# Sums for the memory's output projection: VectorE or GpSimd

## The edit

The two functions that make the sums become usable by any engine. For mo, the weight sums of pairs 0 and 1 and the token sums for k = 0 and 1 leave VectorE's loop of units and are issued on GpSimd, behind its last causal mask of the mixer. There the weight sums wait for the last product of the query projection that reads the same place, and the token sums wait for the query projection's end and for their tokens. Each place and each operation stay the same; the token sums for k = 2 and 3 and the weight sums of pair 2 stay on VectorE.

```diff
-        def seven_token_sums(st, k):
+    def seven_token_sums(e, v, st, k):
 
             b11, b12, b21, b22 = [seven_source(st, j, c) for j in (k, 4 + k) for c in range(2)]
             t1, t2, t3, t4 = [seven_tokens(st, i, k) for i in (1, 2, 3, 4)]
             for j in (k, 4 + k):
                 for c in range(2):
                     for key in seven_keys(st, c, j):
                         e.wait_ge(*at(key))
             v.tensor_tensor(t1, b12, b11, ALU.subtract).then_inc(*e.step((st, "t", 1, k)))
             v.tensor_tensor(t3, b22, b12, ALU.subtract).then_inc(*e.step((st, "t", 3, k)))
             e.wait_ge(*at((st, "t", 1, k)))
             v.tensor_tensor(t2, b22, t1, ALU.subtract).then_inc(*e.step((st, "t", 2, k)))
             e.wait_ge(*at((st, "t", 2, k)))
             v.tensor_tensor(t4, b21, t2, ALU.subtract).then_inc(*e.step((st, "t", 4, k)))
-        def seven_weight_sums(st, p, used=None):
+    def seven_weight_sums(e, v, st, p, used=None):
...
@@ vector_program
             if u >= 2:
                 mem_turned(u - 2, *us[u - 2])
-            if u in (20, 24):
-                seven_weight_sums("mo", (u - 20) // 4)
-            if u >= 30:
-                seven_token_sums("mo", u - 30)
         mem_prob(len(us) - 1)
         mem_turned(len(us) - 2, *us[-2])
         mem_turned(len(us) - 1, *us[-1])
 
         for k in range(2, 4):
-            seven_token_sums("mo", k)
+            seven_token_sums(e, v, "mo", k)
@@ pool_program
             g.affine_select(out=d, in_=d, compare_op=ALU.is_ge, fill=NEG, base=0, pattern=[[-1, P]],
                                    channel_multiplier=1).then_inc(*e.step(("causal", t)))
+        for p in range(2):
+            seven_weight_sums(e, g, "mo", p, ("qm", "seven", 3 if p else 2, "p3"))
+        e.wait_ge(*at(("qm", "seven", 3, "p3")))
+        for k in range(2):
+            seven_token_sums(e, g, "mo", k)
         for b in range(2):
             e.wait_ge(*at(("mo ev", 3, 1, b)))
         g.memset(ub[:, :, 0:2], 0.0).then_inc(*e.step("up pads"))
```

More of the change, by code:

```diff
@@ L481, in tiles_of @@
         return range(CHUNKS[c][0] // P, (CHUNKS[c][0] + CHUNKS[c][1]) // P)
+    def seven_token_sums(e, v, st, k):
+        b11, b12, b21, b22 = [seven_source(st, j, c) for j in (k, 4 + k) for c in range(2)]
+        t1, t2, t3, t4 = [seven_tokens(st, i, k) for i in (1, 2, 3, 4)]
+        for j in (k, 4 + k):
+            for c in range(2):
+                for key in seven_keys(st, c, j):
+                    e.wait_ge(*at(key))
+        v.tensor_tensor(t1, b12, b11, ALU.subtract).then_inc(*e.step((st, "t", 1, k)))
+        v.tensor_tensor(t3, b22, b12, ALU.subtract).then_inc(*e.step((st, "t", 3, k)))
+        e.wait_ge(*at((st, "t", 1, k)))
+        v.tensor_tensor(t2, b22, t1, ALU.subtract).then_inc(*e.step((st, "t", 2, k)))
+        e.wait_ge(*at((st, "t", 2, k)))
+        v.tensor_tensor(t4, b21, t2, ALU.subtract).then_inc(*e.step((st, "t", 4, k)))
+    def seven_weight_sums(e, v, st, p, used=None):
+        w0 = ring.again(e, seven_name(st), 2 * p).rearrange("p (a b) -> p a b", b=256)
+        w1 = ring.again(e, seven_name(st), 2 * p + 1).rearrange("p (a b) -> p a b", b=256)
+        a11, a12, a21, a22 = w0[:, 0:2, :], w0[:, 2:4, :], w1[:, 0:2, :], w1[:, 2:4, :]
+        s1, s2, s3, s4 = [seven_weights(st, p, i) for i in range(4)]
+        e.wait_ge(*at(used))
+        v.tensor_tensor(s1, a21, a22, ALU.add).then_inc(*e.step((st, "s", p, 0)))
+        v.tensor_tensor(s3, a11, a21, ALU.subtract).then_inc(*e.step((st, "s", p, 2)))
+        e.wait_ge(*at((st, "s", p, 0)))
+        v.tensor_tensor(s2, s1, a11, ALU.subtract).then_inc(*e.step((st, "s", p, 1)))
+        e.wait_ge(*at((st, "s", p, 1)))
+        v.tensor_tensor(s4, a12, s2, ALU.subtract).then_inc(*e.step((st, "s", p, 3)))
     def tensor_program(raw):
@@ L1957, in residual @@
                     if p == 0:
-                        seven_weight_sums(st, 2, (st, "seven", 0, "p3"))
+                        seven_weight_sums(e, v, st, 2, (st, "seven", 0, "p3"))
                     for m in range(2 * p - 2, 2 * p):
@@ L2189, in first_block @@
             for k in range(2):
-                seven_token_sums(l, k)
-            seven_weight_sums(l, 0)
+                seven_token_sums(e, v, l, k)
+            seven_weight_sums(e, v, l, 0)
             e.wait_ge(*at((l, "gate vectors")))
@@ L2210, in first_block @@
             for k in range(2, 4):
-                seven_token_sums(l, k)
-            seven_weight_sums(l, 1)
+                seven_token_sums(e, v, l, k)
+            seven_weight_sums(e, v, l, 1)
             for m in range(6):
@@ L2466, in vector_program @@
             "memq", (c,), KD, x_of, lambda k, t0, tn: H3[:, k, t0:t0 + tn], lambda k, c: vec("norm_mem", k)))
-        seven_weight_sums("qm", 1)
+        seven_weight_sums(e, v, "qm", 1)
         for k in range(4):
-            seven_token_sums("qm", k)
-        seven_weight_sums("qm", 2)
+            seven_token_sums(e, v, "qm", k)
+        seven_weight_sums(e, v, "qm", 2)
         for p in range(1, 4):
@@ L2484, in vector_program @@
             if p == 1:
-                seven_weight_sums("qm", 3, ("qm", "seven", 1, "p3"))
+                seven_weight_sums(e, v, "qm", 3, ("qm", "seven", 1, "p3"))
             e.wait_ge(*at(("qm", "seven", p, "p4")))
```

## The computation

```python
def memory_attention(h, mem_n, w_mq, w_mkv, w_mo):
    Bn, S, D = h.shape
    q = (h @ w_mq).reshape(Bn, S, MEM_HEADS, MEM_HEAD_DIM)
    k, v = jnp.split(mem_n @ w_mkv, 2, axis=-1)
    ...
    s = jnp.einsum('bqhd,bkhd->bhqk', q, k).astype(jnp.float32) * (MEM_HEAD_DIM ** -0.5)
    p = jax.nn.softmax(s, axis=-1)
    o = jnp.einsum('bhqk,bkhd->bqhd', p, v.astype(jnp.float32)).astype(h.dtype).reshape(Bn, S, D)
    return o @ w_mo
```

## The kernel as it stood

| what | value |
|---|---|
| median time | 3626.06 us |
| profiled execution's own time | 3623.92 us |
| its span, first to last instruction | 3622.1 us |
| PE (TensorE) busy | 3446.2 us, 95% of the span |
| DVE (VectorE) busy | 1569.8 us, 43% |
| ACT (ScalarE) busy | 1007.4 us, 28% |
| POOL (GpSimd) busy | 73.5 us, 2% |
| granted TensorE clock, mean | 0.98 of full speed |
| one VectorE sum of 128x512 in the memory attention (lines 1879 to 1898) | 0.68 to 0.69 us |
| one GpSimd TENSOR_TENSOR of 128x512, mean of line 2699 | 1.251 us |

### Profiler output for the unedited kernel

How to read it: one execution, slowest core, us unless ns; L and a number is a source line. 1 busy time by engine, 2 the same in 40 slices (tenths; PEclk the granted TensorE clock), 3 DMA queues, 4 the chain that set the end, 5 groups by cost and what they waited for, 6 DMA issues and landing times.

```text
span 3622.1 us, 31111 instructions
## 1 busy us (share of the span) xinstructions
PE 3446.2 (95%) x12370; PEld 1816.9 (50%) x12370; DVE 1569.8 (43%) x2824; ACT 1007.4 (28%) x2125; POOL 73.5 (2%) x91
## 2 busy tenths in 40 slices
PE   7999999999999999999999999899889999999998
PEld 3556555555456445444566455664444444444443
DVE  2056191144056351542343463654345555253433
ACT  4244112002244011122688745531111000000001
POOL 0000000020000000100000000000000000000000
PEclk9999999999999999999999999899999999999999
DMA  5100121131000101111101002111001101111111
GB/s 206 56 6 13 57 87 61 53 108 38 26 7 13 34 32 47 41 45 40 41 24 36 27 21 70 48 46 48 24 18 40 47 35 45 42 42 42 40 41 64
DMA packets 49903, 163.72 MB, mean 45 GB/s; under 512 B 5296, under 2 KB 8624, under 8 KB 49085
## 3 DMA queue, kind: packets, MB, share of 16 engines
q1 hardware_dynamic: 44890, 145.82, 11.6%
q10 hardware_dynamic: 4868, 15.91, 1.3%
HBM read 157.46 MB, written 11.32 MB: 47 GB/s over the span
## 4 chain that ended last, share of the span: by engine, by line
PE 85%; DVE 7%; ACT 6%; issue 1%; SPq 1%; DMA 0%; POOL 0%; DVEq 0%; ACTq 0%; POOLq 0%
PE ps L520 34%; PE ps L1189 14%; PE ps L549 8%; PE ps L961 5%; PE ps L677 4%; PE ps L972 2%; ACT sb L1725 2%; PE ps L700 2%; PE ps L856 2%; PE ps L689 2%; PE ps L984 1%; PE ps L1039 1%; PE ps L1050 1%; PE ps L1138 1%; DVE sb L1998 1%
## 5 line engine op out<-in xcount | busy, mean ns | idle before, releaser
L520 PE MATMUL ps<-sb 128*128 128x512 f32 (+1 forms) x3088 | 1241.0, 563 | 14.0 <-ACT sb L1528 6.7
L520 PEld LDWEIGHTS ps<-sb 128*128 128x128 f32 x3088 | 589.1, 191 | 659.7 <-issue 634.8
L1248 ACT ACTIVATE sb<-ps 128x512 f32<-128x512 f32 (+10 forms) x709 | 350.4, 510 | 1516.9 <-PE ps L520 467.0
L1189 PE MATMUL ps<-sb 128*128 128x512 f32 x1232 | 531.6, 594 | 2.8 <-DVE sb L2604 2.8
L1189 PEld LDWEIGHTS ps<-sb 128*128 128x128 f32 x1232 | 234.5, 190 | 299.3 <-issue 293.9
L549 PE MATMUL ps<-sb 128*128 128x512 f32 x672 | 291.5, 594 | 2.4 <-ACT sb L1248 1.9
L961 PE MATMUL ps<-sb 128*128 128x512 f32 x512 | 232.5, 602 | 0.0
L549 PEld LDWEIGHTS ps<-sb 128*128 128x128 f32 x672 | 127.3, 190 | 163.5 <-issue 156.7
L1725 ACT ACTIVATE sb<-sb 128x384 int8<-128x384 f32 (+2 forms) x192 | 184.4, 962 | 1.0 <-DVE sb L2267 0.5
L1290 ACT ACTIVATE sb<-sb 128x512 f32<-128x512 f32 x128 | 74.6, 610 | 365.9 <-DVE sb L2551 122.5
L2134 DVE SCALAR_TENSOR_TENSOR sb<-sb 128x1310 f32<-128x1310 f32 (+1 forms) x120 | 161.7, 1426 | 0.0
(11 more groups left out here) (245 smaller groups left out, 3105.2 us busy)
## 6 DMA issues: line engine op xcount, KB each, us to landing
sb<-in_w_in SPq DMA_DIRECT2D x73, 512.0 KB, 3.3
sb<-in_w_ada SPq DMA_DIRECT2D x48, 512.0 KB, 4.4
sb<-in_w_up SPq DMA_DIRECT2D x44, 512.0 KB, 3.3
sb<-in_w_down SPq DMA_DIRECT2D x24, 384.0 KB, 3.0
sb<-in_w_out SPq DMA_DIRECT2D x16, 512.0 KB, 3.7
sb<-in_w_mkv SPq DMA_DIRECT2D x16, 512.0 KB, 3.3
rows_dram<-vec_dram ACTq DMA_DIRECT2D x1, 6906.0 KB
sb<-rows_dram ACTq DMA_DIRECT2D x6, 1024.0 KB, 5.5
```

What stands on the lines that cost most here:

```text
L520: ins = mm(ps[:, 0:tn], w[:, k, :], src(k, t0, tn), start=(k == 0), stop=(k == nk - 1))
L1189: ins = mm(ps[:, 0:512], stationary(k), moving(k), start=(first and k == 0), stop=(k == 3), skip_group_check=not first)
L1248: return act(out, in_, func, scale=scale)
```

## Forecast, written ahead of the run

It took VectorE's and TensorE's alternating work in the memory attention as the chain of waits; 15.9 us off, less 1 to 3 us of contention, gave 3612 us, range 3607 to 3619 us.

## Timing with the edit

New time over old: 0.9964, so close to no change.

The kernel after the change takes 3611.47 us (median of six runs, 3608.86 to 3614.76), against 3625.82 us for the kernel before in the same comparison: a ratio of 0.9964, 95% interval 0.9954 to 0.9974. That is 14.4 us less.

What follows compares the result with a forecast made beforehand.

Steps and rivals of the forecast that it cites:

- That VectorE and TensorE follow each other here, and the sums lie on the chain: Memory attention: in a group of four units VectorE's and TensorE's work alternate, both on the chain of waits; sixteen sums leave VectorE.
- 15.9 us off, as the groups of four units with sums in them shrink to ordinary ones and the value products regain their speed: Two weight groups shrink to 9.40 us, 3.9 and 4.1 us off; the last group loses 7.9 us of sums and slow products.
- That the gain stays, and GpSimd is early enough: TensorE runs unbroken into the output projection; GpSimd's eight token sums take 10 us, with some 15 us of slack.
- Contention of 1 to 3 us, as some twelve scalings stretched by up to 0.25 us: Beside busy GpSimd, VectorE's scalings (0.35 us, reading and writing SBUF) stretch, some twelve of them, giving back 1 to 3 us.
- The strongest way to the other side, all of VectorE's operations stretched: Beside GpSimd's 20 us of sums, TensorE's clock falls in up to four groups, 4 us each: 3626 us; slower had 0.03.
- a sum's 1.21 us instead of 0.68 as a stretch: Evidence for contention: a VectorE sum took 1.21 us instead of 0.68 beside a busy GpSimd.

## Looking back

### Why the time came out as it did

The main cause: before the change, sixteen sums stood in VectorE's program ahead of the copy that lets TensorE make the value products, so they lay on the chain of waits, and TensorE's clock fell behind the longer pauses. With the sums moved to GpSimd and cut to two columns each there, the memory attention took 76.11 us in place of 92.15, so the sums had cost 16.0 us there. Four sets of four sums took 2.53 us each on the timeline, 10.1 us. The value products behind them, at a lower clock, took 5.10, 5.28 and 6.56 us in place of 3.67, which is 5.9 us. The chain of waits of the kernel before shows the first set ahead of the copy (line 2500) and the slow products behind it (line 1138), and those behind the second set:

```profile
2617.33 0.60 DVE sb L1893
2617.93 0.60 DVE sb L1894
2618.53 0.61 DVE sb L1896
2619.17 0.69 DVE sb L1898
...
2620.65 0.34 DVE sb L2500
2621.13 5.10 PE ps L1138 x8
...
2634.42 5.28 PE ps L1138 x8
```

With the sums in full on GpSimd, contention (VectorE held up by GpSimd's operations) gave back 3.5 us: the memory attention took 79.61 us, and the kernel went from 3625.82 to 3611.47 us.

- *That VectorE and TensorE follow each other here, and the sums lie on the chain*: right. With the sums kept on VectorE but placed where it waits for TensorE anyway, the memory attention took 76.35 us. VectorE's load was the same; only its order changed. So the gain does not come from a second engine, and GpSimd was not needed for it.
- *15.9 us off, as the groups of four units with sums in them shrink to ordinary ones and the value products regain their speed*: right; 16.0 us without contention.
- *That the gain stays, and GpSimd is early enough*: right. The output projection's first 168 matmul instructions ran in one piece of 72.10 us before and after. GpSimd's last token sum ended at 2647.5 us of the span, 8.5 us before the projection began, and ten more microseconds of products come ahead of the first that uses the sums.
- *Contention of 1 to 3 us, as some twelve scalings stretched by up to 0.25 us*: this step failed, in kind and in size; contention cost 3.5 us. Six scalings of the probabilities were longer, by 0.15 to 1.1 us: one that meets a GpSimd sum is held until that sum is over and ends about 0.15 us later (0.50, 0.77, at worst 1.44 us instead of 0.35). These cost 1.8 us on the chain. The rest was not foreseen: TensorE's clock was 0.68 in the last value products, which took 5.37 us; without GpSimd's work they took 3.67 us at full clock, 1.7 us less. That they slow down with GpSimd's work is shown; that it comes about by the longer pauses of TensorE ahead of them is the likely reading.
- *The strongest way to the other side, all of VectorE's operations stretched*: it did not come. Copies and maxima, which read PSUM, kept their 0.41 us beside GpSimd.

The trace of the kernel before already had such waits, where the prediction read a sum's 1.21 us instead of 0.68 as a stretch. In the first layer VectorE's sums and GpSimd's additions took turns there (GpSimd's six additions from 756.07 us on, which the prediction's rows set beside that sum, came nine microseconds later). Two of VectorE's sums there, and the GpSimd additions that they met:

```profile
747.99 1.21 DVE L1882 TENSOR_TENSOR sb<-sb 128x512 f32<-128x512 f32 x1
749.23 1.09 DVE L1884 TENSOR_TENSOR sb<-sb 128x512 f32<-128x512 f32 x1
```

```profile
747.48 1.17 POOL L2691 TENSOR_TENSOR sb<-sb 128x256 f32<-128x256 f32 x1
748.73 1.05 POOL L2693 TENSOR_TENSOR sb<-sb 128x256 f32<-128x256 f32 x1
```

The sums ended at 749.20 and 750.32 us, 0.55 and 0.54 us after these additions. In both places a meeting cost what was left of the other engine's operation, up to all of it.

The Trainium skill, page "SBUF — State Buffer", section "SBUF: two separate sides", says that VectorE and GpSimd share one pair of SBUF ports as an exclusive lock, taken for a whole instruction by the one that starts first, and that VectorE's operations need it only in a mode with two ports or with two SBUF inputs. This trace agrees in that a scaling waited for a whole GpSimd sum (1.44 us beside one of 1.26 us) and the operations that read PSUM did not wait (0.41 us). Who starts first does not settle it by the starts on record: two scalings that began 0.03 us ahead of a GpSimd sum waited for it all the same. In which mode the scaling ran, no run here shows.

The forecast of 3612 us lies 0.5 us from the measured 3611.47 us, and that is in part luck. It counted on 14 us. The memory attention gave 12.5 us in the profiled executions, about 1.5 us less, since contention was mis-sized. Another 1.7 us came from a place that the forecast did not name: 576 matmul instructions of the feed-forward part, some 145 us behind the memory attention, took 247.47 us in place of 249.16, with TensorE's clock at 1.00 in place of 0.66 in their first 5 us. The two make 14.2 us, and the medians differ by 14.4 us. Why that clock differs stays open.

Which of the two placements is faster is shown for the memory attention (76.35 us on VectorE where it waits for TensorE, 79.61 us on GpSimd), not for the whole time: their ratios to the kernel before, 0.9949 (0.9932 to 0.9965) and 0.9964 (0.9954 to 0.9974), overlap.

### What to carry to other kernels

Before work goes to another engine, look in the timeline for the engine's own wait in the same loop: behind the operation that releases the next engine, the same sums on the same engine cost 0.24 us of the memory attention in place of 16.0. Price added pauses twice, once for their length and once for the clock that TensorE shows behind them. And price contention by whole operations of the other engine, not by a percentage: short scalings that meet GpSimd operations of 1.3 us wait for what is left of them.

### What was not expected of the hardware

- A VectorE scaling of 128x256 from SBUF to SBUF ended 0.14 to 0.16 us after the GpSimd sum that it met, in nine of ten meetings in two kernels. In the tenth it had begun 0.06 us ahead of the sum and kept its 0.35 us, while the sum took 1.43 us; two that began 0.03 us ahead waited and took 1.44 and 1.45 us.
- The clock in the memory attention's last value products was 0.68 where the two groups of units ahead of them took 10.69 and 8.89 us (sums on GpSimd). It was 1.00 where these took 9.35 and 8.72 us (GpSimd's sums cut to two columns), and also where they took 9.34 and 8.96 us (sums on VectorE, where it waits for TensorE). So in these three traces the delay in the earlier of the two groups sets the slow case apart; the slow products cost 1.7 us more.
- In the feed-forward part TensorE pauses for 2.60 us ahead of 576 matmul instructions, in all five traces. Behind it the clock of the first 5 us was 0.66 in two kernels and 1.00 in three: the length of the pause alone did not decide.
